# First mixer in another order, 1/rms behind the projections, and an eviction times 1/rms for every up tile of the feed-forwards

## The chip, the core and the metric

The kernel runs on one core of a Trainium2 chip: TensorE (PE) multiplies into eight PSUM banks; VectorE (DVE), ScalarE (ACT) and GpSimd (POOL) work from PSUM and SBUF, and SyncE (SP) issues the loads. The metric is the device time of one execution in microseconds, lower is better.

## The reference

256 tokens of width 1024 pass through two blocks in float32. The first has two layers of `x = x + mixer(rmsnorm(x) * g)` and `x = x + conv_ffn(rmsnorm(x) * g)`; the first mixer is a state-space one (SSD, 32 heads in 4 groups), the second a differential attention of 8 heads. The second block has two hybrid layers (two kinds of attention side by side), which the change leaves alone. What matters here:

```python
def rmsnorm(x, g):                      # per token
    return x * rsqrt(mean(x * x) + eps) * g
def conv_ffn(xn, up_w, conv_w, conv_b, down_w):
    h = causal_dwconv(xn @ up_w, conv_w, conv_b)      # 3 taps along the tokens
    g, u = h[..., :2816], h[..., 2816:]
    return (silu(g) * u) @ down_w
```

The factor `rsqrt(mean(x * x) + eps)` (below: 1/rms) is one number per token, so it commutes with a projection: `(x * r * g) @ W` is `r * ((x * g) @ W)`.

## The kernel before

Activations lie with the channels on the partitions: a tile is 128 channels x 256 tokens, x is eight of them (`xT`). Float32 accuracy comes from splits into high and low parts: ScalarE rounds a weight tile to `w_hi`, VectorE forms `w_lo = raw - w_hi`, the same is done for operands (`h_hi`, `h_lo` for a normed x, `g_hi`, `g_lo` for what goes into a down or output step), and each product is three matmuls: `w_hi h_hi`, `w_hi h_lo`, `w_lo h_hi`.

A *unit* is one weight tile of 128 x 1024 that is split and then used in 24 matmuls: a projection tile (8 values of k times 3) or a down/output step (8 output tiles times 3). All units stand in one list (`weight_chunks`). SyncE loads them in pairs into four raw slots; `ahead(u)` in ScalarE's and VectorE's programs splits all units up to u, into five split slots (`LEAD` = 4 ahead of the unit in use).

Each engine's program is an order written out by hand, with semaphores between them. PSUM banks are handed out by `ring_order`/`ring_plan`: each key takes the next bank of a ring of four, and TensorE waits in `ring()` until the last user of that bank has been read.

- **Norm** (`norm_sum`, `norm`): squares on ScalarE; adds of squares on VectorE ("V") or GpSimd ("G") by `NORM_ADDS`, the rest ("-") and the sum over partitions by TensorE with a matrix of ones; Ln and Exp on ScalarE give `rstd_sb`; then for each k VectorE multiplies `x * g * rstd` (L1559), ScalarE rounds it to `h_hi` (L1108), VectorE forms `h_lo` (L1567).
- **First mixer**: `ssd_projections` makes 28 tiles (8 for B and C, 16 for x, 4 of z), the first 24 with a convolution of four taps (ScalarE identity, VectorE L1653). `ssd_scan` goes over the 32 heads: TensorE spreads a head's decays (`decays`), VectorE subtracts (`differences`, L1680), ScalarE takes exps (L1188), VectorE multiplies to the tile `mt` (`times_cb`, L1691), TensorE makes y (`head_y`). `AHEAD` = 3 heads are opened in advance. `CORE_FILL` says at which heads TensorE does two further z tiles or two output steps in between. GpSimd gates y with silu(z) and adds squares (L2166, L2175), `group_sum` and `group_norm` norm each group of 8 heads; then `g_hi`/`g_lo` and the output steps.
- **Feed-forward** (`ffn`): 44 up tiles; after every fourth two down steps, into banks 4 to 7. ScalarE evicts an up tile with the middle tap and bias (L1275), VectorE adds the two other taps from PSUM (L1783), ScalarE takes silu, VectorE the product (L1795) and its split (L1596). VectorE also does 24 *ada* steps (L1756, a 128x1024 reduction for the second block).
- **Attention**: 20 items (16 qk tiles, 4 double v tiles) between the heads' work (`attn_items`, `ATTN_FILL`); each qk tile is copied by VectorE (L1868), normed per head (L1307 square, L1876) and rotated (L1883, GpSimd's cosine, L1886).
- **End of a stage** (`out_finish`, `out_residual`): the last two steps run output tile by output tile, VectorE adds each to `xT` (L1580), ScalarE squares it (L1113).

## Time and profile before

| | |
|---|---|
| three runs, us | 1183.57, 1178.18, 1181.42 (median 1181.42) |
| profiled execution, us | 1185.94 |
| its span | 1184.6 |
| TensorE busy | 1071.6 (90%) |
| VectorE busy | 847.0 (71%) |
| ScalarE busy | 673.7 (57%) |
| GpSimd busy | 45.3 (4%) |

Times inside the profile count from the span's start. Roughly, the first mixer lasts to 274, the first feed-forward to 469, the attention to 639, the second feed-forward to 834, and the hybrid layers to the end. "Idle before" is the time for which an engine stood before an instruction, with what ended the wait. "Issue" is waiting that no recorded release explains.

### The profile page before, as it was taken

To read this page: it belongs to the slowest core of one execution; us is meant where nothing else is said; L and a number is where in the kernel's file an instruction comes from. 1 tells how busy PE (TensorE), PEld (TensorE's weight loads), DVE (VectorE), ACT (ScalarE), POOL (GpSimd) and SP (SyncE) were. 2 spreads that over 40 slices of the span, in tenths; PEclk is the share of its full clock that TensorE was granted. 3 is DMA by queue.
4 is the path that set the end of the run, shared out by engine and by line. 5 is a ranking of instruction groups with operands and counts; after the bars stand their busy time and mean duration, and the time that the engine had idled before them with its cause. 6 is when DMAs were issued, how large, how long until landed. Compare 5 with 4: busy or idle time off the path is not lost.

```text
span 1184.6 us, 21316 instructions
## 1 busy us (share of the span) xinstructions
PE 1071.6 (90%) x8371; PEld 1003.1 (85%) x8371; DVE 847.0 (71%) x1754; ACT 673.7 (57%) x1311; POOL 45.3 (4%) x58
## 2 busy tenths in 40 slices
PE   4998889888999998778898999999899998899996
PEld 4998767588999998777787999999797888797886
DVE  6997655657988988655665988888846665847654
ACT  5666554546655555445555655556545675646672
POOL 0000111110000000011100000000000000000000
PEclk9999997899999999889998999999899999999998
DMA  7354122225677765322334686775343334333310
GB/s 305 143 184 173 72 107 72 71 100 203 245 267 271 269 233 175 108 107 87 92 107 173 248 324 250 274 274 189 107 156 111 95 103 183 114 136 113 108 31 36
DMA packets 51091, 190.02 MB, mean 160 GB/s; under 512 B 3888, under 2 KB 28720, under 8 KB 30128
## 3 DMA queue, kind: packets, MB, share of 16 engines
q1 hardware_dynamic: 50992, 188.66, 44.5%
q8 instruction: 67, 1.10, 0.4%
q14 instruction: 32, 0.26, 0.1%
HBM read 187.59 MB, written 1.05 MB: 159 GB/s over the span
## 4 chain that ended last, share of the span: by engine, by line
PE 69%; issue 13%; DVE 11%; ACT 5%; POOL 2%; DMA 0%; POOLq 0%; DVEq 0%; ACTq 0%
PE bank L602 67%; DVE w_lo L1553 3%; PE bank L988 1%; ACT w_hi L1095 1%; POOL arena L2166 1%; DVE sq L1577 1%; POOL arena L2175 1%; DVE sq L1559 1%; DVE arena L2133 1%; ACT arena L1330 1%; DVE h_lo L1567 0%; ACT L1083 0%; DVE xT L2137 0%; DVE arena L1783 0%; DMA xT<-x 0%
## 5 line engine op out<-in xcount | busy, mean ns | idle before, releaser
L602 PE MATMUL bank<-h_hi,w_hi 128*128 128x256 f32 x1544 | 447.5, 290 | 17.8 <-ACT h_hi L1108 14.0
L602 PE MATMUL bank<-h_hi,w_lo 128*128 128x256 f32 x1544 | 441.1, 286 | 5.5 <-DVE w_lo L1553 5.5
L602 PE MATMUL bank<-h_lo,w_hi 128*128 128x256 f32 x1544 | 441.4, 286 | 0.1
L1553 DVE TENSOR_TENSOR w_lo<-raw_sb,w_hi 128x1024 fp32r<-128x1024 f32 (+1 forms) x297 | 360.8, 1223 | 110.9 <-ACT w_hi L1095 109.6
L1095 ACT ACTIVATE w_hi<-raw_sb 128x1024 fp32r<-128x1024 f32 (+1 forms) x297 | 310.7, 1051 | 80.9 <-PE bank L602 80.7
L602 PEld LDWEIGHTS bank<-h_hi,w_hi 128*128 128x128 f32 x1544 | 298.7, 193 | 33.6 <-issue 26.7
L602 PEld LDWEIGHTS bank<-h_hi,w_lo 128*128 128x128 f32 x1544 | 298.2, 193 | 5.8 <-DVE w_lo L1553 5.8
L602 PEld LDWEIGHTS bank<-h_lo,w_hi 128*128 128x128 f32 x1544 | 298.1, 193 | 1.3 <-DVE h_lo L1567 1.1
L602 PE MATMUL bank<-g_hi,w_hi 128*128 128x256 f32 x672 | 194.0, 289 | 15.7 <-DVE g_lo L1596 7.7
L602 PE MATMUL bank<-g_lo,w_hi 128*128 128x256 f32 x672 | 191.8, 285 | 0.0
L602 PE MATMUL bank<-g_hi,w_lo 128*128 128x256 f32 x672 | 191.7, 285 | 0.0
L602 PEld LDWEIGHTS bank<-g_hi,w_hi 128*128 128x128 f32 x672 | 129.8, 193 | 18.5 <-issue 18.2
L602 PEld LDWEIGHTS bank<-g_lo,w_hi 128*128 128x128 f32 x672 | 129.8, 193 | 0.0
L602 PEld LDWEIGHTS bank<-g_hi,w_lo 128*128 128x128 f32 x672 | 129.8, 193 | 0.0
L1275 ACT ACTIVATE arena<-bank,params_sb 128x256 f32<-128x256 f32 x88 | 49.6, 564 | 99.3 <-PE bank L602 99.3
L1783 DVE SCALAR_TENSOR_TENSOR arena<-bank,params_sb,arena 128x255 f32<-128x255 f32 (+1 forms) x176 | 84.6, 481 | 28.1 <-ACT arena L1275 25.0
L602 PE MATMUL bank<-arena 128*64 128x128 f32 (+8 forms) x728 | 81.0, 316 | 6.1 <-DVE arena L2067 3.4
L602 PEld LDWEIGHTS bank<-arena 128*64 128x64 f32 (+4 forms) x728 | 55.3, 159 | 20.9 <-issue 9.9
L1458 ACT ACTIVATE arena<-arena 128x128 f32<-128x128 f32 (+1 forms) x96 | 42.5, 444 | 50.3 <-DVE arena L2067 50.3
L1596 DVE TENSOR_TENSOR g_lo<-arena,g_hi 128x256 fp32r<-128x256 f32 x84 | 35.0, 426 | 45.3 <-ACT g_hi L1120 45.3
L602 PE MATMUL bank<-w_hi,h_hi 128*128 128x256 f32 (+1 forms) x160 | 48.9, 306 | 14.3 <-issue 10.7
L1756 DVE CUSTOM_DVE_ANT_0 arena<-arena 128x1024 f32<-128x1024 f32 x48 | 57.6, 1219 | 0.0
(178 smaller groups left out, 1153.5 us busy)
## 6 DMA issues: line engine op xcount, KB each, us to landing
raw_sb<-w_up SPq DMA_DIRECT2D x44, 1024.0 KB, 4.8
arena<-w_ada SPq DMA_DIRECT2D x24, 1024.0 KB, 6.3
raw_sb<-w_down SPq DMA_DIRECT2D x22, 1024.0 KB, 4.8
raw_sb<-w_ssd_in SPq DMA_DIRECT2D x20, 1024.0 KB, 4.8
raw_sb<-w_qz SPq DMA_DIRECT2D x20, 1024.0 KB, 4.8
raw_sb<-w_ssd_out SPq DMA_DIRECT2D x8, 1024.0 KB, 4.8
raw_sb<-w_attn_in SPq DMA_DIRECT2D x8, 1024.0 KB, 4.8
raw_sb<-w_out SPq DMA_DIRECT2D x32, 256.0 KB, 3.7
```

Of the source, the lines that this page charges most:

```text
L602: return pe.matmul(out, lhsT, rhs, start=start, stop=stop, skip_group_check=True)
L988: t = pe.transpose(bank[2 + j][:, at:at + P], b_e[n % 2][:, slot * S + kt * P:slot * S + (kt + 1) * P], ident)
L1095: act.activation(hi_of(v), raw_of(v), ACT.Copy).then_inc(sem("whi"), 1)
L1275: act.activation(f_acc[m % 6], bank[RING["up", layer, m][0]][:, 0:S], ACT.Identity, bias=par("ffn_conv", col + FFN_TAPS * 2 * FF_TILES), s ...
L1330: act.activation(e, e, ACT.Exp, bias=st4[:, slot:slot + 1], scale=-1.0, accum_out=st4[:, 4 + slot:5 + slot]).then_inc(sem("aexp"), 1)
L1458: act.activation(e, e, ACT.Exp, bias=st4[:, slot:slot + 1], scale=-1.0, accum_out=st4[:, 4 + slot:5 + slot]).then_inc(sem("bexp"), 1)
L1553: dve.tensor_tensor(lo_of(v), raw_of(v), hi_of(v).bitcast(F32), ALU.subtract).then_inc(sem("wlo"), 1)
L1559: dve.scalar_tensor_tensor(tile(sq, k), tile(xT, k), gain(k), rstd_sb[:, :], ALU.mult, ALU.mult).then_inc(sem("norm"), 1)
L1577: dve.tensor_tensor(tile(sq, into), tile(sq, into), tile(sq, of), ALU.add).then_inc(sem("sumV"), 1)
L1596: dve.tensor_tensor(tile(g_lo, g % GU_SLOTS), full, tile(g_hi, g % GU_SLOTS).bitcast(F32), ALU.subtract).then_inc(sem("glo"), 1)
L1756: dve.tensor_tensor_reduce(w, w, ada_c, 1.0, 0.0, ALU.mult, ALU.add, ada_sums[:, s:s + 1]).then_inc(sem("adas"), 1)
L1783: dve.scalar_tensor_tensor(acc[:, back:S], b[:, 0:S - back], par("ffn_conv", col + (FFN_TAPS - 1 - back) * 2 * FF_TILES), acc[:, back:S], ...
```

## The change

1. *First mixer.* Units come in the order `IN_ORDER` (z of group 0 after the first 12 conv tiles). Projections take all eight banks. Group 0 is opened, and the first `AHEAD` = 5 heads, after conv tile 20 instead of after the last projection. Decays and `mt` share eight slots. `CORE_FILL` and the place of the group sums are new tables; two groups' openings use banks 4 to 6.
2. *Norms of the feed-forwards and of the attention* (`LATE`). `h_hi` is now ScalarE's rounding of `x * g` and `h_lo` VectorE's `low_part`, both inside `out_residual`, before 1/rms is known. Squares are added by GpSimd (`STEADY`). TensorE sums them after its first three tiles. `norm` (8 + 8 VectorE instructions and 8 of ScalarE) is left out there.
3. *Feed-forwards.* VectorE evicts each of the 44 up tiles with a factor `rstd_sb` into `f_up` (`up_evict`, L1834 in the changed kernel), one tile ahead of its taps; identity and taps read `f_up` from SBUF. The first tiles 3 to 6 go to banks 4 to 7, so the first down step waits for the seventh eviction. "No second operands" in the change's name means that operands with 1/rms in them are made for none of these tiles.
4. *Attention.* The copy of a qk tile becomes a product with `rstd_sb`; a v tile, whose tokens lie on partitions, takes 1/rms as ScalarE's scale, which needs four 1-column matmuls in the norm sum. Seven items instead of five run before the first head; splits go one unit further ahead, and VectorE's stand behind an item's evictions instead of before.

```diff
-AHEAD = 3
+AHEAD, HEAD_SLOTS = 5, 8
+IN_ORDER = (list(range(BC_TILES + GT)) + list(range(CONV_TILES, CONV_TILES + GT)) + list(range(BC_TILES + GT, CONV_TILES)))
+SCAN_FROM = CONV_TILES - 4
+CORE_FILL = [(1, "z", 2), (4, "z", 3), (7, "z", 4), (10, "z", 5), (13, "out", 0), (15, "out", 1), (18, "z", 6), (20, "z", 7),
+             (23, "out", 2), (27, "out", 3)]
+GROUP_SUM_AT = {10: 0, 18: 1, 26: 2}
...
+ATTN_FIRST = 7
+ATTN_FILL = {0: [7, 8], 1: [9, 10], 2: [11, 12], 3: [13, 14], 4: [15, 16, 17], 5: [18, 19]}
...
-NORM_ADDS = ("GVGVGVV-", BURST, BURST, BURST, BURST, "--------")
+STEADY = "GGGGGGG-"
+NORM_ADDS = ("GVGVGVV-", STEADY, STEADY, STEADY, BURST, "--------")
+LATE = (N_FFN0, N_MIX1, N_FFN1)
+FIRST_UP, UP_SLOTS = 7, 7
...
             def ffn(layer, n):
-                norm_sum(n)
...
+                project([up(0), up(1), up(2)], [ring(("up", layer, m))[:, 0:S] for m in range(3)], (n, False))
+                norm_sum(n)
                 for m in range(3, 2 * FF_TILES):
                     project([up(m)], [ring(("up", layer, m))[:, 0:S]])
                     if m % 4 == 3 and m > 4:
+                        if m == 7:
+                            pe.wait_ge(*lay("ups", layer, FIRST_UP))
...
             def residual_square(n, m):
                 act.wait_ge(sem("res"), KD * (n - 1) + m + 1)
+                if n in LATE:
+                    act.activation(tile(h_hi, m), tile(xT, m), ACT.Identity, bias=0.0, scale=gain(n, m)).then_inc(sem("hhi"), 1)
...
+            def low_part(n, m):
+                dve.wait_ge(sem("hhi"), operands(n, False, m))
+                dve.scalar_tensor_tensor(tile(h_lo, m), tile(xT, m), gain(n, m), tile(h_hi, m).bitcast(F32),
+                                         ALU.mult, ALU.subtract).then_inc(sem("hlo"), 1)
...
+                def up_evict(m):
+                    dve.wait_ge(sem("unit"), UNIT_OF[f"w_up{layer}", m] + 1)
+                    dve.tensor_tensor(f_up[m % UP_SLOTS], bank[RING["up", layer, m][0]][:, 0:S], rstd_sb[:, 0:S],
+                                      ALU.mult).then_inc(sem("ups"), 1)
...
-                        ahead(UNIT_OF[f"w_up{layer}", m] + LEAD)
-                        b, acc = bank[RING["up", layer, m][0]], f_acc[m % 6]
+                        ahead(UNIT_OF[f"w_up{layer}", max(m, min(m + 2, 3))] + LEAD)
+                        if m == 0:
+                            dve.wait_ge(sem("rstd"), 2 * n + 2)
+                            for j in range(3):
+                                up_evict(j)
+                        elif 2 <= m < 2 * FF_TILES - 1:
+                            up_evict(m + 1)
+                        b, acc = f_up[m % UP_SLOTS], f_acc[m % 6]
...
-                            ahead(u + LEAD)
-                            dve.wait_ge(sem("unit"), u + 1)
-                            dve.tensor_copy(tile(q_sb if m < KD else k_sb, m % KD),
-                                            bank[RING["qk", m][0]][:, 0:S]).then_inc(sem("qraw"), 1)
+                            dve.wait_ge(sem("unit"), u + 1)
+                            dve.tensor_tensor(tile(q_sb if m < KD else k_sb, m % KD), bank[RING["qk", m][0]][:, 0:S],
+                                              rstd_sb[:, 0:S], ALU.mult).then_inc(sem("qraw"), 1)
...
+                    if i < len(ATTN_ITEMS):
+                        ahead(u + LEAD + 1)
```

**TensorE where the first feed-forward begins.** `g_hi`, `g_lo` belong to the last output step, `sq,ones` is the norm's sum, `h_hi`, `h_lo` the operands of the first up tiles. Before:

```order
L602 MATMUL bank<-g_hi,w_hi 128x256
L602 MATMUL bank<-g_lo,w_hi 128x256
L602 MATMUL bank<-g_hi,w_lo 128x256
L602 MATMUL bank<-sq,ones 128x256 x3
L602 MATMUL bank<-h_hi,w_hi 128x256
L602 MATMUL bank<-h_lo,w_hi 128x256
L602 MATMUL bank<-h_hi,w_lo 128x256
L602 MATMUL bank<-h_hi,w_hi 128x256
```

Now the up tiles follow the output step at once:

```order
L623 MATMUL bank<-g_hi,w_hi 128x256
L623 MATMUL bank<-g_lo,w_hi 128x256
L623 MATMUL bank<-g_hi,w_lo 128x256
L623 MATMUL bank<-h_hi,w_hi 128x256
L623 MATMUL bank<-h_lo,w_hi 128x256
L623 MATMUL bank<-h_hi,w_lo 128x256
```

and the sum, with two matmuls instead of three, stands behind the 72 matmuls of three tiles:

```order
L623 MATMUL bank<-h_hi,w_hi 128x256
L623 MATMUL bank<-h_lo,w_hi 128x256
L623 MATMUL bank<-h_hi,w_lo 128x256
L623 MATMUL bank<-sq,ones 128x256 x2
L623 MATMUL bank<-h_hi,w_hi 128x256
L623 MATMUL bank<-h_lo,w_hi 128x256
L623 MATMUL bank<-h_hi,w_lo 128x256
```

So the sum has moved from in front of the stage to behind its third tile.

**VectorE inside a feed-forward.** Two up tiles and the splits that follow an odd one; `w_lo` is a unit's split, `arena<-bank,params_sb,arena` a tap, `arena<-arena` the gate's product, `g_lo` its split. Before:

```order
L1553 TENSOR_TENSOR w_lo<-raw_sb,w_hi 128x1024
L1783 SCALAR_TENSOR_TENSOR arena<-bank,params_sb,arena 128x255
L1783 SCALAR_TENSOR_TENSOR arena<-bank,params_sb,arena 128x254
L1795 TENSOR_TENSOR arena<-arena 128x256
L1553 TENSOR_TENSOR w_lo<-raw_sb,w_hi 128x1024
L1783 SCALAR_TENSOR_TENSOR arena<-bank,params_sb,arena 128x255
L1783 SCALAR_TENSOR_TENSOR arena<-bank,params_sb,arena 128x254
L1596 TENSOR_TENSOR g_lo<-arena,g_hi 128x256
L1553 TENSOR_TENSOR w_lo<-raw_sb,w_hi 128x1024 x2
```

Now, with the eviction `arena<-bank,rstd_sb` of the next tile ahead of each pair of taps:

```order
L1600 TENSOR_TENSOR w_lo<-raw_sb,w_hi 128x1024
L1834 TENSOR_TENSOR arena<-bank,rstd_sb 128x256
L1853 SCALAR_TENSOR_TENSOR arena<-arena,params_sb 128x255
L1853 SCALAR_TENSOR_TENSOR arena<-arena,params_sb 128x254
L1865 TENSOR_TENSOR arena<-arena 128x256
L1600 TENSOR_TENSOR w_lo<-raw_sb,w_hi 128x1024
L1834 TENSOR_TENSOR arena<-bank,rstd_sb 128x256
L1853 SCALAR_TENSOR_TENSOR arena<-arena,params_sb 128x255
L1853 SCALAR_TENSOR_TENSOR arena<-arena,params_sb 128x254
L1653 TENSOR_TENSOR g_lo<-arena,g_hi 128x256
L1600 TENSOR_TENSOR w_lo<-raw_sb,w_hi 128x1024 x2
```

One instruction per tile is new, and the two last `w_lo` stand behind an eviction that waits for a tile of TensorE.

**VectorE in the attention, at a qk tile.** `COPY` is the eviction of the tile, the three instructions behind it the norm and rotation of earlier tiles. Before:

```order
L1553 TENSOR_TENSOR w_lo<-raw_sb,w_hi 128x1024
L1868 COPY arena<-bank 128x256
L1876 SCALAR_TENSOR_TENSOR arena<-arena,params_sb 128x256
L1883 TENSOR_TENSOR arena<-bank,alibi_sb 128x256
L1886 TENSOR_TENSOR arena<-arena 128x256
```

Now:

```order
L1937 TENSOR_TENSOR arena<-bank,rstd_sb 128x256
L1946 SCALAR_TENSOR_TENSOR arena<-arena,params_sb 128x256
L1953 TENSOR_TENSOR arena<-bank,alibi_sb 128x256
L1956 TENSOR_TENSOR arena<-arena 128x256
L1600 TENSOR_TENSOR w_lo<-raw_sb,w_hi 128x1024
```

The split has moved from ahead of the eviction to behind the item's other work.

## Rows read from the trace of the kernel before

**Rows 1.** The profile's page, section 1: busy us (share of span) xinstructions.

```profile
PE 1071.6 (90%) x8371; PEld 1003.1 (85%) x8371; DVE 847.0 (71%) x1754; ACT 673.7 (57%) x1311; POOL 45.3 (4%) x58
```

**Rows 2.** Busy time by stage: us, each engine's busy (xinstructions), clock, DMA share, GB/s.

```profile
108.00:250.00 142.00, 118.10 (x688) 95.53 (x686) 84.42 (x192) 72.94 (x147) 19.86 (x27) 0.86 0.23 82
...
507.00:605.00 98.00, 83.76 (x580) 75.35 (x578) 61.20 (x160) 54.58 (x135) 14.44 (x13) 0.93 0.30 97
```

**Rows 3.** Waits of TensorE, 108 to 274: line <- releaser: total us, times, longest.

```profile
PE bank L602 <- POOL arena L2175: 5.2, 2, 4.0
PE bank L602 <- DVE g_lo L1596: 5.2, 2, 3.9
...
PE bank L602 <- DVE sq L1693: 3.8, 2, 3.4
```

**Rows 4.** Waits of TensorE, 469 to 639.

```profile
PE bank L602 <- issue: 12.2, 4, 3.7
PE bank L602 <- DVE arena L1876: 4.9, 4, 3.6
PE bank L602 <- ACT arena L1307: 2.7, 2, 2.3
```

**Rows 5.** Timeline of TensorE, first border: start, us, instruction [idle <- releaser].

```profile
275.40 1.53 PE L602 MATMUL bank<-sq,ones 128*128 128x256 f32 x6 [1.10 <-DVE sq L1577]
279.23 0.35 PE L602 MATMUL bank<-h_hi,w_hi 128*128 128x256 f32 x1 [2.30 <-ACT h_hi L1108]
```

**Rows 6.** Busy time by engine in the first feed-forward, 310 to 430.

```profile
310.00:430.00 120.00, 120.00 (x1013) 120.00 (x1012) 106.24 (x166) 66.43 (x99) 0.00 (x0) 1.00 0.72 264
```

**Rows 7.** VectorE's groups there: first taps: busy us, mean ns, idle before, releaser.

```profile
L1783 DVE SCALAR_TENSOR_TENSOR arena<-bank,params_sb,arena 128x255 f32<-128x255 f32 x28 | 13.4, 480 | 8.5 <-ACT arena L1275 8.5
```

**Rows 8.** Waits of TensorE, 0 to 108.

```profile
PE bank L602 <- DVE arena L1653: 2.0, 1, 2.0
```

**Rows 9.** Busy time and granted clock (behind POOL's) of five short stretches.

```profile
108.00:120.00 12.00, 8.47 (x39) 6.97 (x38) 7.13 (x21) 7.66 (x16) 0.00 (x0) 0.72 0.23 88
220.00:240.00 20.00, 13.05 (x45) 7.74 (x46) 15.29 (x41) 11.88 (x26) 5.31 (x7) 0.72 0.12 50
280.00:290.00 10.00, 10.00 (x74) 10.00 (x74) 5.88 (x14) 6.66 (x11) 0.00 (x0) 0.83 0.86 359
484.00:507.00 23.00, 14.69 (x95) 12.88 (x95) 11.36 (x18) 10.07 (x19) 2.19 (x3) 0.85 0.39 138
523.00:540.00 17.00, 12.92 (x77) 11.61 (x76) 9.27 (x23) 8.77 (x21) 1.45 (x2) 0.80 0.35 123
```

**Rows 10.** Timeline of ScalarE in the scan, at head 14.

```profile
175.57 1.28 ACT L1083 ACT_TABLE_LOAD   x1
```

**Rows 11.** Timeline of TensorE in the scan, at head 15.

```profile
178.83 0.55 PE L602 MATMUL bank<-g_hi,w_hi 128*128 128x256 f32 x1 [3.92 <-DVE g_lo L1596]
```

**Rows 12.** Timeline of VectorE, first border: three residuals.

```profile
270.93 1.08 DVE L1580 TENSOR_TENSOR xT<-bank,xT 128x256 f32<-128x256 f32 x3
```

**Rows 13.** VectorE's groups by form, whole span: busy us, mean ns, idle before.

```profile
L1567 DVE SCALAR_TENSOR_TENSOR h_lo<-sq,h_hi 128x256 fp32r<-128x256 f32 x32 | 13.4, 420 | 0.9
...
L1704 DVE SCALAR_TENSOR_TENSOR arena<-arena,params_sb 128x256 f32<-128x256 f32 x16 | 6.7, 480 | 7.5 <-ACT arena L1210 7.5
```

**Rows 14.** Timeline of VectorE inside the first feed-forward.

```profile
369.74 1.22 DVE L1553 TENSOR_TENSOR w_lo<-raw_sb,w_hi 128x1024 fp32r<-128x1024 f32 x1
370.88 0.99 DVE L1783 SCALAR_TENSOR_TENSOR arena<-bank,params_sb,arena 128x255 f32<-128x255 f32 x2
371.79 0.42 DVE L1795 TENSOR_TENSOR arena<-arena 128x256 f32<-128x256 f32 x1
372.12 1.22 DVE L1553 TENSOR_TENSOR w_lo<-raw_sb,w_hi 128x1024 fp32r<-128x1024 f32 x1
```

**Rows 15.** Timeline of VectorE in the attention, before a v tile.

```profile
526.42 0.42 DVE L1868 COPY arena<-bank 128x256 f32<-128x256 f32 x1
```

**Rows 16.** Timeline of TensorE there.

```profile
526.94 0.55 PE L602 MATMUL bank<-w_hi,h_hi 128*128 128x256 f32 x1 [3.42 <-issue]
```

More of the change, by code:

```diff
@@ L315, in ring_order @@
             yield "turn", ("dt", 18)
[L317 to L324 removed]
+        if m == SCAN_FROM:
+            yield from group(0)
+            for h in range(AHEAD):
+                yield ("dec", h), ("exp", 2 * h + 1)
+    yield "banks", (0, 1, 2, 3)
     for h in range(SSD_HEADS):
@@ L389, in ring_plan @@
 def ring_plan():
-    plan, held, banks = {}, [], (0, 1, 2, 3)
-    for key, end in ring_order():
+    plan, last, banks, turn = {}, {}, (), 0
+    for key, what, *at in ring_order():
         if key == "banks":
-            held, banks = [], end
-            continue
-        n, size = len(held), len(banks)
-        plan[key] = (banks[n % size], held[n - size] if n >= size else None)
-        held.append(end)
+            banks, turn = tuple(what), 0
+        elif key == "sums":
+            last.update({4 + i: ("res", KD * (what - 1) + 2 * (i + 1)) for i in range(4)})
+        else:
+            b = at[0] if at and at[0] is not None else banks[turn % len(banks)]
+            turn += not (at and at[0] is not None)
+            plan[key] = (b, last.get(b))
+            last[b] = what
     return plan
@@ L547, in raw_of, with gain, operands, norms_before @@
             return raw_sb[:, at:at + unit_size(u)]
+        def gain(n, k):
+            return par("mix_g", KD + k) if n == N_MIX1 else par("ffn_g", (n - 1) // 2 * KD + k)
+        def operands(n, full, k):
+            return KD * OPERAND_SETS.index((n, full)) + k + 1
+        def norms_before(n):
+            return KD * sum(i not in LATE for i in range(n))
         def before_last(count, name):
@@ L608, in ring, with project @@
                 return bank[at]
[L610 removed]
+            def project(us, outs, made=None):
                 for k in range(KD):
@@ L1143, in ssd_projections, with conv_silu @@
                 act.activation(small[0:hT, 1:2], par("a_log", rows=hT), ACT.Exp).then_inc(sem("dta"), 1)
-                for m in range(IN_TILES):
+                def conv_silu(m):
+                    table(SILU)
+                    act.wait_ge(sem("tap"), 3 * (m + 1))
+                    act.activation(conv_out[m], in_acc[m % 4], ACT.Silu).then_inc(sem("silu"), 1)
+                for m in IN_ORDER:
                     u = UNIT_OF["w_ssd_in", m]
```

273 lines of the change are left out of this document (139 added, 134 removed).

## Prediction, made before the changed kernel ran

> **What bounds the kernel now.** I read the page first, then busy time by stage, then TensorE's waits, then single instructions where a wait ends. TensorE is busy for 1071.6 of 1184.6 us [rows 1], so what can be won is what lies between its matmuls, and what it does at the lower clock. The table by stage shows where that is [rows 2]: in the first mixer's scan (108 to 250) it is busy for 118.1 of 142 us at a granted clock of 0.86, in the attention's middle (507 to 605) for 83.8 of 98 at 0.93. The waits name the partners: in scan and output, GpSimd's group adds 5.2 us, a g_lo behind ScalarE 5.2, the first head's mt tile 3.4 of 3.8 [rows 3]; in the attention 19.8 us in three kinds, 12.2 of them "issue" [rows 4]. At the border of mixer and feed-forward TensorE waits 1.10 us for the sum of squares and 2.30 for the first normed operand, with a 1.53 us sum between them [rows 5]. The feed-forwards are bound by TensorE alone: in the middle of the first it is busy for all of 120 us, with 1013 matmuls, so 0.1185 us each, 2.84 for a tile of 24, 17.06 for the recurring stretch of four up tiles and two down steps; VectorE is busy for 106.2 of those 120 us [rows 6].
>
> **The change part by part.**
>
> *First mixer.* Eight banks instead of four take away the wait for a tap, 2.0 us [rows 8]. Group 0 and five heads are opened between projections, so the first head's 3.4 us [rows 3] go, and with them the low clock of 108 to 120, (1-0.72) x 12 = 3.4 [rows 9]. Group sums now stand behind a z fill or a whole output pair: 5.2 [rows 3]. Fills at 4, 7, 10 and 18, 20, 23, 27 leave shorter stretches of heads alone; of the low clock of 220 to 240, (1-0.72) x 20 = 5.6 [rows 9], I take 4. Against that, ScalarE's order has the silu of a z group at head 22 and the split for the output pair of head 23 right behind it. Before, the same pairing at heads 14 and 15 cost a table load of 1.28 and 3.92 us of TensorE [rows 10, 11]; it stays there and now comes a second time: 3.9 lost. Sum: 2.0 + 3.4 + 3.4 + 5.2 + 4 - 3.9 = 14 won. Bounds: 2 (only the banks; the rest returns as waits on VectorE, which gets five heads of work inside its conv tiles) and 27 (no loss at head 23, the rest of the low clock back too).
>
> *Borders of the feed-forwards.* The operands no longer wait for 1/rms: TensorE goes from the last output step straight into the first three up tiles. Won at the first: 1.10 + 2.30 [rows 5], a third of the sum, 0.5, as three matmuls become two, and the low clock behind the gap, (1-0.83) x 10 = 1.7 [rows 9]: 5.6. I take the same at the second.
> What replaces it: residual and low part on VectorE take about 0.33 + 0.40 a tile, from three residuals in 1.08 us [rows 12] and a three-operand instruction of 0.48 [rows 13]. Eight tiles need 5.9 us, the last some 2.5 us after TensorE's end, which reaches that operand only at 7 x 9 x 0.1185 = 7.5: no wait. GpSimd's six adds lie under the 72 matmuls (8.5 us).
> The start then hangs on VectorE. From TensorE's end: 8.5 for the three tiles, 1.0 for the sum, five tiles more, so the first down step could begin at 23.8. It needs seven evictions, because the accumulators' banks hold tiles 3 to 6. 1/rms is there at 11.3 (two w_hi, Ln, Exp behind tile 1), three evictions 12.4, table load and first identity 13.0, first taps 13.9, w_hi of tile 7 behind gate and identities 15.6, its w_lo 16.8; then taps 0.91, two rounds of 1.6, one of 2.7, w_lo and the seventh eviction 1.5: 25.1. About 1.5 lost.
>
> *Inside the feed-forwards.* One VectorE instruction more per tile: an eviction from PSUM with 1/rms, 128x256. Its like is the residual, 0.33 apart [rows 12]. The 28 tiles of those 120 us add 9.4: 106.2 + 9.4 = 115.6 of 120 [rows 6]. So VectorE still fits, with 0.6 us to spare in 17. Bounds: nothing, if it lay in the 8.5 us that the first taps waited for ScalarE [rows 7] and these were really free; above, 0.42 + 0.2 unpipelined behind each matmul, 17.4.
> The taps now read SBUF. A three-operand instruction from SBUF took 0.480 us, these from PSUM 0.48 each [rows 7, 13]: nothing won. The Trainium skill, "VectorE: DVE Perf Modes", section on the TRN2 errata, gives SBUF sources 58 cycles of fixed cost and PSUM sources 120 at 0.96 GHz, so by that page each tap would be 65 ns shorter, an estimate, and the 56 taps would give back 3.6 us of the 9.4. The rows show no such difference.
> Where it bites: the eviction of tile m+1 stands ahead of the taps of tile m and, when two down steps follow m, ahead of two w_lo. From TensorE's end of that tile to the w_lo that it wants one tile later run 0.34 + 0.91 + 0.34 + 1.22 [rows 14] and some 0.25 to start and signal, 3.06, against 2.84 + 0.24 until it is wanted: level. The second of the next two down steps wants a g_lo. Counted from the same end, with 1.14 from a w_lo to what follows it [rows 14], its chain is 0.2 + 1.6 for a tile and 2.3 for two w_lo, then 1.1 + 1.1 + 1.6 for an ada step (taken as long as a w_lo), a w_lo and a tile, then 1.1 + 1.7 for w_lo, tile and split: 10.7. Where two ada steps stand there it is 11.9, against 4 x 2.84 = 11.4 until it is wanted: 0.5 to 0.6 lost in three of nine stretches, 1.8; 0.8 more for the others' jitter. With the start 1.5 + 1.8 + 0.8 = 4.1 lost per feed-forward, against 5.6 won: 1.5 won each, 3 in all. Bounds: 12 won, 30 lost.
>
> *Attention.* Its border: I take the 1.10 + 2.30 of the first [rows 5], 3.4. At the start seven items instead of five run before the first scores, and the norm sums have two more items between projection and use: 3.6 (the longest L1876) and 2.3 (the longest L1307) [rows 4]. "Issue": VectorE's copy of a qk tile stood behind a w_lo that waited for a w_hi behind ScalarE's exponentials; it ran at 526.42, and TensorE, whose v tile takes the same bank, began at 526.94 [rows 15, 16]. Now the eviction stands ahead of the w_lo. Of four such waits three are of this kind: 12.2 - 1.4 = 10.8. The low clock behind the first items and the first such wait: (1-0.85) x 23 + (1-0.80) x 17 = 6.9 [rows 9]. Together 27. I take 19: each of eight heads keeps its chain of rotation, cosine on GpSimd, add and scores, and I let a microsecond of it come out at each, by the 2.3 and 3.6 that such chains cost at the start. Bounds: 10 (the "issue" waits alone, some of them) and 27.
>
> **Sum.** 14 + 3 + 19 = 36. The profiled execution took 1185.94 us (span 1184.6 and 1.3 around it), 4.5 above the median of 1181.42; it would become 1150, and the median **1145**.
>
> **The rivals.**
> *VectorE becomes the feed-forwards' bound.* For it: 0.6 us spare in 17 with in-order waits. Against it: the waits it had were for ScalarE, which gets its input earlier now. At 17.4 instead of 9.4 in 120 us it needs 123.6, 3% over: 0.03 x 2 x 187 = 11 lost, so 1156.
> *Slower.* The w_lo behind the eviction comes too late in every stretch, and TensorE waits out a whole chain of eviction, taps and w_lo, 0.42 + 0.99 + 1.22 = 2.6 us [rows 12, 14], in 22 stretches: 57 lost, 1202. It decides from 36/22 = 1.6 us per stretch. Against it: the sum above has the two level, not 1.6 apart, and a late TensorE gives VectorE time.
> *The mixer's new order wins nothing* but its banks, since VectorE was already near full under the conv tiles: 12 less, 1157; with the attention at its lower bound 1166.
> *Shorter taps.* If the taps were shorter from SBUF, at most by the nearest shorter row, a form without a per-partition factor, 0.42 against 0.48 [rows 13], 56 x 0.06 = 3.4 us of 120 come back and the 2.6 lost in each feed-forward vanish: 1140. (This is that page's rule; the trace so far does not bear it out.)
> *All gains return as waits elsewhere*: no change, 1181.
>
> **Chances.** Forecast 0.52; VectorE the bound 0.18; the mixer without gain 0.12; shorter taps 0.05; no change 0.06; slower 0.07. The forecast's own range is 1127 to 1160. The bounds of the unknown costs reach from 1115 to beyond 1190; leaving out the two last cases and the outer ends, 1122 to 1170 holds eight in ten. About 0.5% (6 us) is what a measurement of this kernel can tell from no change: faster by more 0.87, within 0.06, slower 0.07.
>
> **What would show it.** In the profile after: no TensorE wait for sq or h_hi at the three borders; a wait of 1 to 2 us for an L1834 eviction some 24 us into each feed-forward; VectorE busy for about 115 of 120 us in its middle, with TensorE still at 120; qk evictions ahead of w_lo and no "issue" waits of 3.5 us before v tiles; in the scan no wait at the first head, and one for g_lo at head 23. I am wrong if TensorE's waits for w_lo or g_lo in a feed-forward sum to more than 5 us, or if the scan's waits move to VectorE's mt tiles.

## The result, and the profile after

The changed kernel took 1177.1 us (median of 19 runs) beside 1185.97 for the kernel before in 19 runs of its own: a ratio of 0.9928, 95% interval 0.9912 to 0.9945. It is faster by 0.7%, where 3.0% were forecast, and 1177.1 lies above the range. A second set of runs gave 0.9937 (0.9912 to 0.9961). The span of the profiled execution fell from 1184.6 to 1174.3 us.

TensorE's own work stayed [rows 1]. The page of the changed kernel says:

```profile
PE 1068.8 (91%) x8373; PEld 1004.0 (86%) x8373; DVE 864.8 (74%) x1803; ACT 678.4 (58%) x1313; POOL 55.7 (5%) x76
```

So the gain is again what lies between matmuls. For a table by stage, a stage is taken to end with its last down or output step, and the first to begin with TensorE's first projection. The other kernels of the table are the experiments below.

| us | first mixer | feed-forward 0 | attention | feed-forward 1 |
|---|---|---|---|---|
| before | 260.9 | 195.0 | 169.5 | 194.9 |
| changed | 254.4 | 199.8 | 157.1 | 198.8 |
| changed, second profile | 257.1 | 199.8 | 157.1 | 198.9 |
| feed-forwards of before | 254.5 | 195.0 | 158.5 | 193.3 |
| mixer of before | 260.9 | 199.8 | 157.1 | 198.9 |
| ada steps earlier | 257.2 | 198.1 | 158.8 | 198.1 |
| silu one head earlier | 249.7 | 199.7 | 157.0 | 198.8 |
| weighting behind the item | 254.1 | 199.7 | 151.6 | 199.9 |
| second operands from 16 | 257.8 | 191.5 | 158.6 | 191.6 |
| second operands from 12 | 251.7 | 191.9 | 158.6 | 191.9 |
| split ahead of eviction | 251.8 | 199.7 | 181.4 | 198.8 |
| pairs at 25 and 27 | 251.9 | 199.9 | 157.2 | 198.8 |
| combined | 249.4 | 191.9 | 155.7 | 191.9 |
| combined, pairs at 25 and 30 | 252.3 | 192.0 | 155.4 | 191.9 |

Changed against before: 6.5 won in the mixer, 12.4 in the attention, 0.6 ahead of the first projection, and 4.8 and 3.9 **lost** in the feed-forwards; 0.4 lost in the hybrid layers. But for rounding, that is the 10.3 us of span.

What TensorE waited for in scan and output of the changed kernel, 108 to 267, where before had [rows 3] (line, what it waited for, total us, times, longest):

```profile
PE bank L623 <- DVE g_lo L1653: 10.1, 3, 4.4
PE bank L623 <- DVE arena L1763: 4.2, 2, 2.5
PE bank L623 <- ACT g_hi L1158: 3.4, 1, 3.4
PE bank L623 <- POOL arena L2248: 3.2, 1, 3.2
PE bank L623 <- ACT sq L1236: 2.7, 1, 2.7
...
```

Compare 10.1 us for g_lo with 5.2 before; the waits for GpSimd fell from 5.2 to 3.2; that for the first head's mt is gone, and a wait of 2.7 for an exponential stands at the last conv tile instead.

In the first feed-forward, 267 to 467:

```profile
PE bank L623 <- DVE g_lo L1653: 4.9, 4, 3.8
PE bank L623 <- DVE arena L1834: 1.4, 1, 1.4
```

and in the attention, 467 to 624, where before had [rows 4]:

```profile
PE bank L623 <- ACT arena L1389: 9.3, 4, 3.3
PE bank L623 <- DVE arena L1956: 3.8, 3, 3.0
PE bank L623 <- issue: 2.7, 3, 1.7
PE bank L623 <- DVE g_lo L1653: 2.5, 1, 2.5
...
```

The 1.4 us for L1834 is the start of the feed-forward: the first down step began 25.2 us after the last output step of the mixer, 25.1 was forecast. Of the 4.9 us for g_lo, 3.84 are one wait at the **end** of the stage, which the prediction does not have:

```profile
458.58 0.55 PE L623 MATMUL bank<-g_hi,w_hi 128*128 128x256 f32 x1 [3.84 <-DVE g_lo L1653]
```

VectorE's timeline ahead of it (start, us, instruction):

```profile
449.28 0.42 DVE L1834 TENSOR_TENSOR arena<-bank,rstd_sb 128x256 f32<-128x256 f32 x1
...
450.86 1.22 DVE L1814 CUSTOM_DVE_ANT_0 arena<-arena 128x1024 f32<-128x1024 f32 x1
...
453.14 0.42 DVE L1834 TENSOR_TENSOR arena<-bank,rstd_sb 128x256 f32<-128x256 f32 x1
453.48 0.99 DVE L1853 SCALAR_TENSOR_TENSOR arena<-arena,params_sb 128x255 f32<-128x255 f32 x2
...
455.85 1.00 DVE L1853 SCALAR_TENSOR_TENSOR arena<-arena,params_sb 128x255 f32<-128x255 f32 x2
...
458.00 0.43 DVE L1653 TENSOR_TENSOR g_lo<-arena,g_hi 128x256 fp32r<-128x256 f32 x1 [0.48 <-ACT g_hi L1158]
```

TensorE ended its last up tile at 448.9. VectorE is still at the eviction of the tile before (449.28, L1834); an ada step (L1814), splits, and the taps of three tiles (L1853) follow, and the last g_lo ends at 458.43. The stage's last two down steps want it at 454.7, since only two down steps of 2.84 us each stand between the last tile and them. In the kernel before, the last up tile ended at 457.7 and the last g_lo at 461.3, ahead of the 463.4 at which it was wanted there:

```profile
460.89 0.43 DVE L1596 TENSOR_TENSOR g_lo<-arena,g_hi 128x256 fp32r<-128x256 f32 x1 [0.48 <-ACT g_hi L1120]
```

Busy time and granted clock (behind POOL's) in the middle of that stage, then of the 5.47 us behind the wait, then of the rest up to the stage's end:

```profile
310.00:430.00 120.00, 118.92 (x993) 118.28 (x993) 111.30 (x189) 66.06 (x98) 0.00 (x0) 1.00 0.71 257
458.58:464.05 5.47, 5.47 (x26) 5.47 (x27) 4.87 (x8) 3.47 (x7) 0.00 (x0) 0.50 0.56 196
464.05:466.85 2.80, 2.80 (x25) 2.80 (x25) 2.78 (x6) 1.97 (x6) 1.62 (x3) 0.99 0.53 217
```

In the middle VectorE is busy for 111.3 of 120 us (106.2 before [rows 6], 115.6 forecast), and TensorE is no longer busy all the time. Behind the wait TensorE's clock is at its lower level, 1.2 GHz: the 48 matmuls from 458.58 to 466.85 took 8.27 us, at 0.1185 each they would take 5.69. So the end costs 3.84 + 2.58 = 6.4 us. The second feed-forward has nearly the same wait, but there the lower level lasts for 3.6 us and not 5.47:

```profile
815.44 0.36 PE L623 MATMUL bank<-g_hi,w_hi 128*128 128x256 f32 x1 [3.85 <-DVE g_lo L1653]
```

```profile
815.44:819.02 3.58, 3.58 (x18) 3.58 (x18) 3.43 (x5) 2.25 (x3) 0.00 (x0) 0.53 0.42 176
```

Its 48 matmuls take 7.31 us, and the end costs 3.85 + 1.62 = 5.5 us. The two ends differ by the 0.9 by which the losses, 4.8 and 3.9, differ.

### The profile page after: what moved, and what is told of

Read it like the earlier page. It is cut to its first block, busy times and chain, and to the rows that moved or that the text cites. A ratio compares the mean times of both kernels' runs of the same rounds, so it can differ in the third digit from the quotient of the medians.

```text
span 1174.3 us, 21397 instructions
## 1 busy us (share of the span) xinstructions
PE 1068.8 (91%) x8373; PEld 1004.0 (86%) x8373; DVE 864.8 (74%) x1803; ACT 678.4 (58%) x1313; POOL 55.7 (5%) x76
## 4 chain that ended last, share of the span: by engine, by line
PE 59%; DVE 18%; issue 16%; ACT 5%; POOL 2%; DMA 0%; POOLq 0%; ACTq 0%; DVEq 0%
PE bank L623 58%; DVE w_lo L1600 6%; DVE arena L1853 2%; DVE arena L1814 2%; PE bank L1020 1%; DVE arena L1834 1%; ACT w_hi L1126 1%; DVE g_lo L1653 1%; POOL arena L2248 1%; POOL arena L2239 1%; ACT arena L1376 1%; DVE arena L2207 1%; DVE arena L1865 1%; ACT arena L1366 0%; ACT arena L1369 0%
## 5 line engine op out<-in xcount | busy, mean ns | idle before, releaser
L623 PE MATMUL bank<-h_hi,w_hi 128*128 128x256 f32 x1544 | 446.1, 289 | 11.7 <-ACT h_hi L1144 8.1
L1126 ACT ACTIVATE w_hi<-raw_sb 128x1024 fp32r<-128x1024 f32 (+1 forms) x297 | 306.0, 1048 | 52.6 <-PE bank L623 52.4
L623 PE MATMUL bank<-g_hi,w_hi 128*128 128x256 f32 x672 | 199.7, 297 | 32.8 <-DVE g_lo L1653 22.5
L623 PEld LDWEIGHTS bank<-g_hi,w_hi 128*128 128x128 f32 x672 | 134.9, 201 | 37.7 <-issue 34.4
L623 PEld LDWEIGHTS bank<-g_lo,w_hi 128*128 128x128 f32 x672 | 134.6, 200 | 0.0
L623 PEld LDWEIGHTS bank<-g_hi,w_lo 128*128 128x128 f32 x672 | 134.4, 200 | 0.0
L1321 ACT ACTIVATE arena<-arena,params_sb 128x256 f32<-128x256 f32 x88 | 52.5, 598 | 141.0 <-DVE arena L1834 139.1
L623 PE MATMUL bank<-arena 128*64 128x128 f32 (+10 forms) x776 | 94.7, 326 | 7.3 <-DVE arena L1956 3.8
L1853 DVE SCALAR_TENSOR_TENSOR arena<-arena,params_sb 128x255 f32<-128x255 f32 (+1 forms) x176 | 84.3, 479 | 3.7 <-ACT arena L1321 0.6
L623 PEld LDWEIGHTS bank<-arena 128*64 128x64 f32 (+4 forms) x776 | 62.2, 162 | 27.4 <-issue 12.5
L1814 DVE CUSTOM_DVE_ANT_0 arena<-arena 128x1024 f32<-128x1024 f32 x48 | 57.6, 1219 | 0.0
L1834 DVE TENSOR_TENSOR arena<-bank,rstd_sb 128x256 f32<-128x256 f32 x88 | 36.5, 418 | 24.2 <-PE bank L623 24.2
```

The lines of the kernel that those rows point to most:

```text
L623: return pe.matmul(out, lhsT, rhs, start=start, stop=stop, skip_group_check=True)
L1126: act.activation(hi_of(v), raw_of(v), ACT.Copy).then_inc(sem("whi"), 1)
L1321: act.activation(f_acc[m % 6], f_up[m % UP_SLOTS], ACT.Identity, bias=par("ffn_conv", col + FFN_TAPS * 2 * FF_TILES), scale=par("ffn_conv" ...
L1814: dve.tensor_tensor_reduce(w, w, ada_c, 1.0, 0.0, ALU.mult, ALU.add, ada_sums[:, s:s + 1]).then_inc(sem("adas"), 1)
L1834: dve.tensor_tensor(f_up[m % UP_SLOTS], bank[RING["up", layer, m][0]][:, 0:S], rstd_sb[:, 0:S], ALU.mult).then_inc(sem("ups"), 1)
L1853: dve.scalar_tensor_tensor(acc[:, back:S], b[:, 0:S - back], par("ffn_conv", col + (FFN_TAPS - 1 - back) * 2 * FF_TILES), acc[:, back:S], ...
```

## The experiments

Each changes the kernel after the change, unless it says otherwise. Ratios are to the kernel before, in runs of the same set.

**Feed-forwards of before.** Norms, bursts of adds and evictions of the kernel before, the rest as changed. The core:

```diff
-LATE = (N_FFN0, N_MIX1, N_FFN1)
+LATE = (N_MIX1,)
...
-                up_evict(m + 1)
-                b, acc = f_up[m % UP_SLOTS], f_acc[m % 6]
+                b, acc = bank[RING["up", layer, m][0]], f_acc[m % 6]
```

> The changed kernel with the feed-forwards of the kernel before (their norms, evictions and bursts of adds), the new mixer and attention kept. Theory A: the feed-forwards are where the change loses, and they lose at their ends (a wait of 3.84 us for the last g_lo, then 2.5 us of matmuls at the lower clock, in each): each becomes 4 to 5 us shorter, 199.8 and 199.0 to about 195 each, and the whole 1168 (ratio to before 0.985). Rival B: the stage times differ because of what surrounds them (the mixer's end and the attention's start share VectorE with them): the sum stays within 3 us of 1177.

Measured: 1165.24 us, ratio 0.9847 (0.9793 to 0.9901). The feed-forwards are back at 195.0 and 193.3, mixer and attention keep what they had won. So the change loses in the feed-forwards, and not through their neighbours. That it loses at their ends is not shown by this run.

**Ada steps earlier.**

```diff
-        upto = max(0, -(-ADA_STEPS * (i + 1 - ADA_FROM) // (FF_TILES - ADA_FROM)))
+        upto = min(ADA_STEPS, max(0, -(-ADA_STEPS * (i + 1 - ADA_FROM) // (FF_TILES - 2 - ADA_FROM))))
```

> The changed kernel with the 24 ada steps of a feed-forward spread over gates 4 to 19 instead of 4 to 21, so VectorE has none before the last four up tiles, and never two ahead of an odd gate. Theory A (VectorE is late at the end because the last pair of down steps wants its g_lo 5.7 us after the last up tile, where the other pairs have 11.4): two ada steps of 1.14 less there, the wait at the end falls from 3.84 to about 1.5 and the low clock behind it goes in part; the three waits of 0.6 where two ada steps stand ahead of an odd gate go too: 4 to 6.5 us shorter per feed-forward, 1165 to 1169 in all. Rival C (VectorE is the bound of the whole stage, so the steps cost the same wherever they stand): the wait at the end becomes waits before, 1175 to 1178.

Measured: 1171.46, 0.9898 (0.9853 to 0.9943); the feed-forwards 198.1 and 198.1, 1.7 and 0.7 shorter. TensorE's waits in the first:

```profile
PE bank L623 <- DVE g_lo L1653: 4.5, 9, 1.6
...
```

The longest is now 1.6, at the end, and behind it the clock stays up, with 48 matmuls in 5.76 us:

```profile
461.98:467.74 5.76, 5.76 (x48) 5.76 (x49) 5.37 (x10) 3.76 (x8) 0.00 (x0) 1.00 0.61 216
```

So the end gave back 2.27 + 2.5, as theory A has it. But the other eight stretches wait 0.36 each now and take 17.8 us instead of 17.2. That is not theory C's lack of time: VectorE itself stands idle for 1.1 us in each of them, ahead of an eviction whose tile TensorE has not ended. Its waits from 312 to 455:

```profile
DVE arena L1834 <- PE bank L623: 9.1, 8, 1.1
```

What these stretches share is the place of the ada steps. In the changed kernel three stretches wait 0.36; VectorE ahead of the wait at 417.24:

```profile
405.43 0.42 DVE L1834 TENSOR_TENSOR arena<-bank,rstd_sb 128x256 f32<-128x256 f32 x1 [1.68 <-PE bank L623]
...
409.29 1.22 DVE L1814 CUSTOM_DVE_ANT_0 arena<-arena 128x1024 f32<-128x1024 f32 x1
...
410.43 1.22 DVE L1814 CUSTOM_DVE_ANT_0 arena<-arena 128x1024 f32<-128x1024 f32 x1
...
416.68 0.42 DVE L1653 TENSOR_TENSOR g_lo<-arena,g_hi 128x256 fp32r<-128x256 f32 x1
```

Two ada steps stand between the eviction that waited for TensorE and the second g_lo of the pair, 11.7 us in all; a stretch with one there takes 10.5 (423.22 to 433.74) and does not wait. That place is ahead of an even gate (4, 10 and 16 in the changed kernel), not of an odd one as theory A had it, and the edit put two steps ahead of every even gate from 4 to 18. So A's mechanism holds at the end and in the stretches, and this edit lost in the stretches some 3 of the 4.8 us that it won at the end. Two steps ahead of odd gates alone were not run.

**Second operands.** The name says that the change has none; here they come back. Up tiles from SWITCH on use operands with 1/rms in them, made in h_hi and h_lo under two down steps; those tiles are evicted by ScalarE and tapped from PSUM.

```diff
+FIRST_UP, UP_SLOTS, SWITCH = 7, 7, 16
...
-                        elif 2 <= m < 2 * FF_TILES - 1:
+                        elif 2 <= m < SWITCH - 1:
                             up_evict(m + 1)
+                        if m == SWITCH - 2:
+                            for k in range(KD):
+                                dve.wait_ge(sem("hhi"), operands(n, True, k))
+                                dve.tensor_tensor(tile(h_lo, k), tile(sq, k), tile(h_hi, k).bitcast(F32),
+                                                  ALU.subtract).then_inc(sem("hlo"), 1)
```

> The changed kernel with second operands in its feed-forwards: VectorE and ScalarE make x * g / rms in h_hi and h_lo again between up tile 15 and tile 16 (under the two down steps there), so only 16 of the 44 up tiles are evicted by VectorE with 1/rms; the other 28 are evicted by ScalarE and tapped from PSUM as in the kernel before. Ada steps start at gate 8. Theory A' (what is lost is VectorE time, 0.335 us per evicted tile, of which a stretch with three ada steps has none left and the end too little): no waits of 0.36 from tile 16 on, none at the end, perhaps 2 us once at the switch; the starts stay won: each feed-forward 189 to 192 us instead of 199.8 and 199.0, the whole 1160 to 1164 (ratio 0.979 to 0.983). Rival C' (the taps and splits are late for another reason than the evictions, so the end still waits): 1172 to 1177.

Measured: 1165.07, 0.9823 (0.9804 to 0.9843); the feed-forwards 191.5 and 191.6, 8.3 and 7.2 shorter.

> As the run before, with the switch at tile 12 and ada steps from gate 6: 12 evictions instead of 16. Theory A': four evictions less, and two more stretches for the ada steps; the switch stands where VectorE is still catching up from the start, so the wait there is longer (2 to 4 us): 1160 to 1166. Rival C': 1172 to 1177.

Measured: 1161.85, 0.9786 (0.9757 to 0.9816); 191.9 and 191.9. All waits of TensorE in the first feed-forward of the second of these:

```profile
PE bank L625 <- DVE arena L1844: 1.4, 1, 1.4
PE bank L625 <- DVE w_lo L1610: 0.6, 1, 0.6
```

No wait for a g_lo is left, neither in the stretches nor at the end; the switch costs 0.6 and not 2 to 4. Theory A' holds in that the evictions made the waits. That VectorE's time ran out is not what the trace shows: in one stretch of this kernel it is busy for 16.94 of 17.08 us, in one of the changed kernel for 16.54 of 17.19, and here TensorE waits for nothing:

```profile
342.27:359.35 17.08, 17.08 (x146) 17.08 (x145) 16.94 (x28) 9.98 (x15) 0.00 (x0) 1.00 0.91 342
```

The chain counted from an eviction that waits for TensorE's tile fits that; no run separates the eviction's place from its time. Against the kernel before these feed-forwards win 3.1 and 3.0 us: the 4.5 and 4.4 of their starts (below) less the switch and some tenths.

**Silu one head earlier.**

```diff
-                    if i == 6 and g + 1 < SSD_GROUPS:
+                    if i == 5 and g + 1 < SSD_GROUPS:
                         silu_group(g + 1)
```

> The changed kernel with the silu of a z group one head earlier in ScalarE's program (head 21 instead of 22, 13 instead of 14, 5 instead of 6), so that it no longer stands right ahead of the split for the output pairs at heads 23 and 15. Theory D: the waits for g_lo of 3.92 and 4.37 us there come from the table load (1.28) and the silu of 1024 columns ahead of g_hi: they fall to below 2 each, and the mixer becomes 4 to 6 us shorter, 1171 to 1173. Rival E: ScalarE's whole work per head is the limit there, so that the decays of the heads come later instead and TensorE waits the same time for mt tiles: 1176 to 1178.

Measured: 1169.43, 0.9876 (0.9832 to 0.9919). TensorE at heads 15 and 23:

```profile
172.70 0.35 PE L623 MATMUL bank<-g_hi,w_hi 128*128 128x256 f32 x1 [1.54 <-DVE g_lo L1653]
...
209.34 0.55 PE L623 MATMUL bank<-g_hi,w_hi 128*128 128x256 f32 x1 [4.79 <-DVE g_lo L1653]
```

Theory D is right at head 15 (3.92 before this edit) and wrong at head 23 (4.38). ScalarE just ahead of head 23's split:

```profile
203.79 1.28 ACT L1114 ACT_TABLE_LOAD   x1
205.09 1.06 ACT L1244 ACTIVATE arena<-arena 128x1024 f32<-128x1024 f32 x1
206.16 1.28 ACT L1114 ACT_TABLE_LOAD   x1
...
208.34 0.71 ACT L1158 ACTIVATE g_hi<-arena 128x256 fp32r<-128x256 f32 x2
```

Two table loads and the silu, 3.6 us, still stand in one piece ahead of g_hi (L1158). With this edit an output pair of 5.7 us lies beside the same piece at head 13; heads 21 and 22 have no fill and last about 1.1 us each, so one head earlier gains nothing there. TensorE's waits in this mixer, behind the start, sum to 22.6 us, 25.6 in that of the changed kernel.

**Pairs at heads 25 and 27.**

```diff
-             (23, "out", 2), (27, "out", 3)]
-GROUP_SUM_AT = {10: 0, 18: 1, 26: 2}
+             (25, "out", 2), (27, "out", 3)]
+GROUP_SUM_AT = {10: 0, 18: 1, 27: 2}
```

(with the silu one head earlier, too)

> The changed kernel with the silu one head earlier (as in the run that showed 1.54 instead of 3.92 us at head 15 and 4.8 at head 23), the output pair of head 23 at head 25, and the group sum of head 26 at 27, behind its output pair. Theory D' (at head 23 the wait is ScalarE's two table loads and a silu, 3.6 us, for which heads 21 to 23 of 1.1 us give no cover, so two heads more and the pair itself must stand between; the group sum waits for GpSimd's last add 3.2 us, which the pair covers): the wait for g_lo falls to below 2.5, that for GpSimd goes, the mixer becomes 243 to 247 us from its first projection instead of 254.4 (249.7 with the silu alone), the whole 1166 to 1170. Rival E' (ScalarE and VectorE are late by then anyway, and the wait moves to the mt tiles of heads 24 and 25): the mixer stays at 249 to 250.

Measured: 1172.12, 0.9885 (0.9865 to 0.9905); the mixer 251.9, so not the 243 to 247 of D'.

```profile
PE bank L623 <- DVE g_lo L1653: 7.2, 4, 2.0
PE bank L623 <- ACT g_hi L1158: 6.9, 1, 6.9
PE bank L623 <- ACT sq L1236: 5.1, 3, 2.7
```

The wait for GpSimd is gone and no g_lo wait exceeds 2.0, but the last g_hi, 3.4 before, is waited for 6.9 us: the later group sum makes the third group's norm late. The waits moved: behind the start they sum to 24.0 us in this mixer, 25.6 in that of the changed kernel and 22.6 with the silu alone.

**Mixer of before.** Order of units, rings, fills and group sums of the kernel before:

```diff
-AHEAD, HEAD_SLOTS = 5, 8
+AHEAD = 3
...
-GROUP_SUM_AT = {10: 0, 18: 1, 26: 2}
...
-    yield "banks", range(8)
+    yield "banks", (0, 1, 2, 3)
```

> The changed kernel with the first mixer of the kernel before (order of units, rings, fills, group sums, three heads ahead); norms, feed-forwards and attention stay as changed. Theory H (the new order won what the two traces show, 261 against 254 us from the first projection to the last output step, and it won it in TensorE's clock, since its waits sum to 26 us in both): the mixer takes 259 to 262 us, the whole 1182 to 1185. Rival I (kernels with the same new mixer showed 251.7 to 257.8 us in their profiles, so the 6.6 us may be scatter): the mixer takes 254 to 258, the whole 1175 to 1180.

Measured: 1183.68, 0.9995 (0.9967 to 1.0022); the mixer takes 260.9 again. The changed kernel had 0.9937 in the same runs, so the mixer's order is worth about 0.6%, 6 to 7 us, as theory H has it.

**Split ahead of eviction.** In the attention VectorE splits the next weights ahead of an item's eviction again:

```diff
                             u = UNIT_OF["w_attn_in", m]
+                            ahead(u + LEAD + 1)
                             dve.wait_ge(sem("unit"), u + 1)
```

> The changed kernel with VectorE's split of the next weights ahead of an item's eviction again, as before (same units, one line moved). If the forecast's reason is right (the waits of 3.4 to 3.7 us without a recorded release came from an eviction behind a w_lo): three or four such waits come back ahead of v tiles, the attention gets 6 to 11 us longer, 1183 to 1188. Rival: the waits went because of the larger rings and the seven items ahead of the first head, and the order of split and eviction does nothing: 1175 to 1179.

Measured: 1199.26, 1.0125 (1.0099 to 1.015): the attention takes 181.4, 24 us more. The largest of TensorE's waits in it:

```profile
PE bank L623 <- ACT arena L1389: 11.0, 4, 4.1
PE bank L623 <- issue: 10.1, 4, 3.7
PE bank L623 <- DVE arena L1957: 5.1, 3, 4.4
PE bank L623 <- DVE arena L1938: 4.4, 2, 2.9
```

"Issue" is back at 10.1 us, with the same longest wait of 3.7 as before, and three of the four waits stand ahead of v tiles again (2.83, 1.99 and 3.65). The mechanism is the forecast's, its price more than twice what was expected. The waits of the stage grew by 17.3 us, of which "issue" is 7.3: the norms and rotations behind the evictions are late too, and the clock is 0.91 instead of 0.93.

**Weighting behind the item.**

```diff
-                    scaled(h)
-                    for i in fills[1:]:
+                    attn_items(fills[1], fills[1] + 1)
+                    scaled(h)
+                    for i in fills[2:]:
                         attn_items(i, i + 1)
```

> The changed kernel with VectorE's weighting of a head's attention (five instructions that wait for ScalarE's exponentials) behind the head's second item instead of ahead of it. Theory F: the four waits of 9.3 us in all for ScalarE's square of a head's output come from VectorE: the square stands behind the square of an item, which waits for the item's eviction, which stands behind the weighting; they fall below 4, and the attention becomes 5 to 8 us shorter, 1169 to 1172. Rival G: the waits come from the fills of two items instead of three, which leave nothing for TensorE between a head's values and its mean square: they stay within 2 us of 9.3, and so does the time.

Measured: 1171.29, 0.9885 (0.9843 to 0.9928); the attention 151.6. TensorE's four waits for ScalarE's square (9.3 us in the changed kernel, the longest 3.3), and the stage's clock:

```profile
PE bank L623 <- ACT arena L1389: 5.9, 4, 1.6
```

```profile
466.50:618.00 151.50, 133.11 (x982) 121.27 (x980) 100.36 (x236) 92.16 (x214) 17.36 (x23) 0.97 0.34 112
```

F is half right: the two long waits are halved, and four of about 1.5 stay, for which G's reason fits: nothing stands between a head's values and its mean square. Other waits grew; the sum went only from 18.8 to 18.2 us. The rest of the 5.5 us is the clock, 0.97 instead of 0.93.

**Combined.** Second operands from 12, weighting behind the item, silu earlier.

> Second operands from up tile 12, VectorE's weighting of a head behind its second item, and the silu one head earlier, all in one kernel. If the causes are separate places, their gains add: feed-forwards 7.9 and 6.9 less, attention 5.5 less, mixer 0 to 4.8 less: 1177 - 20 to 25 = 1152 to 1157, ratio to before 0.971 to 0.976. Rival: they share VectorE or the clock and give back a part: 1158 to 1163.

Measured: 1153.12, 0.9735 (0.9702 to 0.9767), the fastest of all. The gains add in the feed-forwards and the mixer; the attention keeps 1.4 of 5.5 (2.9 beside the kernel with second operands alone, which took 158.6), with nearly the same waits (17.6 us) and the clock at 0.93:

```profile
454.30:610.00 155.70, 137.88 (x983) 125.56 (x982) 99.80 (x237) 92.79 (x215) 18.34 (x24) 0.93 0.33 109
```

**Combined, pairs at heads 25 and 30.**

> The same with another order of the scan's fills: output pairs at heads 25 and 30 instead of 23 and 27, the third group sum at head 28. Expected by the theory that a g_lo wait is the time of ScalarE's table loads and norm less the heads in between: the wait at head 23 falls from 4.8 to about 2, that for GpSimd from 3.2 to below 1, and the pair at head 30 covers the norm of the third group, so the last wait of 3.4 goes too, where the run with the pair at 27 had 6.9: 5 to 8 us less than the combined kernel, 1146 to 1151. Rival: the heads that now run without a fill between them wait for VectorE's mt tiles instead: within 2 us of the combined kernel.

Measured: 1156.82, 0.9762 (0.9729 to 0.9795): no better, and 3.7 us above the combined kernel where the rival allowed 2. The wait of the moved pair fell to 1.8 and that for GpSimd to 1.2, nearly as expected, but a new wait of 3.8 for a g_lo came behind them and 2.2 more for an exponential: g_lo 9.2 us in four, exponentials 5.1, and the sum behind the start 23.1 where the combined kernel had 22.6. The waits did not go to the mt tiles, as the rival had it. A pair moved in the scan moved its wait along.

**The changed kernel again.**

> The changed kernel itself, in the same set of runs, for a second profile and a ratio of the same day. If its stages repeat (mixer 254, feed-forwards 199.8 and 198.8, attention 157.1 us within 1 us), differences of more than 1 us between other profiles count. If the mixer scatters by the 3 us either way that other kernels with the same mixer showed, only its waits are compared, not its length.

Feed-forwards and attention repeat within 0.1 us; the mixer takes 257.1 instead of 254.4. The scan, 165 to 255, in the first profile, the second, and in the kernel with second operands from 12, whose mixer is the same:

```profile
165.00:255.00 90.00, 73.84 (x478) 64.53 (x477) 52.95 (x106) 43.84 (x84) 14.55 (x19) 0.89 0.24 83
```

```profile
165.00:255.00 90.00, 73.83 (x462) 64.64 (x461) 50.80 (x104) 42.56 (x83) 14.55 (x19) 0.86 0.22 78
```

```profile
165.00:255.00 90.00, 73.83 (x486) 64.53 (x485) 53.91 (x108) 44.72 (x84) 14.56 (x19) 0.91 0.24 84
```

TensorE is busy for the same 73.8 us in each, but at a clock of 0.89, 0.86 and 0.91, and gets 478, 462 and 486 matmuls done. The waits in the mixer, behind the start, are the same: 25.6, 25.8 and 25.6 us. So in the mixer waits can be compared and lengths only to about 3 us either way; differences between mixers at 249 to 255 say little.

## Why the prediction was wrong, step by step

**The step that failed** is "inside the feed-forwards". The forecast priced the second g_lo of a stretch against "4 x 2.84 = 11.4 until it is wanted" for all stretches alike. Behind the last one no up tiles follow: the last pair wants its g_lo after two down steps, 5.7 us. VectorE's chain took 9.6 there. The kernel before had the same 5.7 and met it in 3.6, since VectorE was not behind. The wait and the low clock behind it, 6.4 us in the first stage and 5.5 in the second, turn the forecast gain of 1.5 each into the losses of 4.8 and 3.9. The run with earlier ada steps shortens the wait to 1.57, those with second operands take it away: the two means that this cause names. This step is 11.7 of the 25.7 us that are missing. The rest are terms of the wrong size: the mixer's waits (6.7 forecast, 1.0 won) and the attention's clock (6.9 forecast, nothing won).

Point by point:

- **Border and start.** Right: no wait for a sum or an operand at the two borders into feed-forwards, 4.1 forecast (5.6 - 1.5), 4.5 measured (29.7 to 25.2 us from stage end to first down step in the first; 4.4 in the second). The wait of 1.42 for the seventh eviction came 24 us into the stage, as forecast.
- **Stretches.** Right, in the reason too: 2.6 forecast, 2.7 measured (from the first down step of the first pair to that of the last, 153.85 to 156.58 us). The three stretches with two ada steps in the chain wait, as forecast, and that chain took 11.7 us (11.9 forecast), 10.5 with one step (10.7 forecast).
- **Shorter taps.** Did not come. Means of the taps from SBUF (L1853), to set beside 480 ns from PSUM [rows 7], and of the eviction:

```profile
L1853 DVE SCALAR_TENSOR_TENSOR arena<-arena,params_sb 128x254 f32<-128x254 f32 x88 | 42.5, 483 | 3.1
L1853 DVE SCALAR_TENSOR_TENSOR arena<-arena,params_sb 128x255 f32<-128x255 f32 x88 | 41.8, 475 | 0.6 <-ACT arena L1321 0.6
L1834 DVE TENSOR_TENSOR arena<-bank,rstd_sb 128x256 f32<-128x256 f32 x88 | 36.5, 418 | 24.2 <-PE bank L623 24.2
```

  483 and 475 ns: the estimate of 65 ns less, by the Trainium skill, "VectorE: DVE Perf Modes", section on the TRN2 errata, is not borne out for this three-operand form.
- **VectorE becomes the bound.** This rival came nearest in the place: it had 5.5 us lost per feed-forward. But it put the loss into a rate, 3% over 187 us; the stretches grew by 1.8%, which the forecast had, and 6.4 and 5.5 us were lost at one place.
- **First mixer.** 14 forecast, 6.5 by the traces (3.8 by the second profile), 6 to 7 by the run that undid it. The waits were to fall by 6.7 (2.0 + 3.4 + 5.2 - 3.9); from the first projection's start they fell from 26.6 to 25.6. The four banks' wait went and the new one at head 23 came (4.38, 3.9 forecast). Wrong: the first head's 3.4 came back as 2.7 at the last conv tile; 5.2 for GpSimd became 3.2, not nothing; two waits were not foreseen, 1.81 for a g_lo at the output pair of head 13 and 2.55 at a decay whose bank VectorE had not read. What was won beyond the waits, 5.5 in the first profile and 3.0 in the second, is left for TensorE's clock (0.92 over the mixer before, 0.94 and 0.93 after), of 7.4 forecast. The forecast's clock terms took whole stretches, where TensorE was busy for 8.47 of 12 and 13.05 of 20 us [rows 9]; by the busy time they are 2.4 and 3.7, and the attention's 6.9 is 4.8. The upper bound of 27 does not follow from the rows either: 14.1, the 3.9 and the 1.6 left of 5.6 make 19.6.
- **Attention.** 19 forecast, 12.4 measured. Waits fell from 30.4 to 18.8, nearly all of it. "Issue" fell by 9.5 (10.8 forecast), the border's waits and the start's 5.9 went as forecast, while the wait for a rotation ahead of the first scores grew from 2.0 to 3.0. The 8 us that were to come out at the heads, "a microsecond at each", came as 9.3 for the square of a head's output (1.4 before), in four places and not eight. The clock was to give 6.9 and gave nothing: 0.93 before and after.
- **Sum.** 36 forecast, 10.3 in the span: 11.7 short in the feed-forwards, 7.5 in the mixer, 6.6 in the attention; 0.2 was won elsewhere. The three runs shown had a median 4.5 below that of the 19; the profiled execution, 1185.94, was the typical one. By its time the nearest rival was "all gains return", 1181, but that is not what happened: 18.9 us were won in mixer and attention, and 8.7 lost in the feed-forwards.
- **Signs.** The waits for g_lo in the feed-forwards, 4.9 us in each, stay just below the 5 that were to show the forecast wrong; that sign leaves out the low clock behind them. The other signs came, except that VectorE was busy for 111.3 and TensorE for 118.9 of the 120 us, where 115 and 120 were named.

Open: why the attention's clock was 0.97 in one kernel and 0.93 in another with nearly the same waits. No run separates it from the scatter that the mixer shows.
